# Moving the reciprocal root of a pre-norm behind the gate and up products in a split-precision decoder trunk

**Profile.** How to read it: one execution, slowest core, us unless ns; L and a number is a source line. 1 busy time by engine, 2 the same in 40 slices (tenths; PEclk the granted TensorE clock), 3 DMA queues, 4 the chain that set the end, 5 groups by cost and what they waited for, 6 DMA issues and landing times. The chain is left out here.

```text
span 1418.6 us, 17528 instructions; the slowest of 8 cores (1402.8 to 1418.6 us)
## 1 busy us (share of the span) xinstructions
PE 1317.4 (93%) x6970; PEld 1121.4 (79%) x6970; DVE 673.2 (47%) x1019; ACT 477.4 (34%) x841; POOL 171.8 (12%) x192
## 2 busy tenths in 40 slices
PE   4899999999999999999998878899997998978997
PEld 3688878778888888888887667688987786978997
DVE  3623333334342424242567773544343583466874
ACT  4312111111111111112146554443333353466773
POOL 0400000000110000000004462000003341120100
PEclk9999999999999999999999897899998695578999
DMA  6211133333451112121232442211025554455882
GB/s 193 50 45 51 39 72 70 65 70 68 110 156 45 45 45 60 30 60 45 60 89 75 134 63 82 80 49 54 31 88 169 174 170 163 129 169 174 288 260 82
DMA packets 49484, 138.42 MB, mean 98 GB/s; under 512 B 10075, under 2 KB 17933, under 8 KB 49331
## 3 DMA queue, kind: packets, MB, share of 16 engines
q1 hardware_dynamic: 31136, 109.07, 24.8%
q0 software_dynamic: 9696, 20.06, 7.1%
q10 hardware_dynamic: 8572, 8.16, 2.4%
HBM read 130.17 MB, written 9.75 MB: 99 GB/s over the span
## 5 line engine op out<-in xcount | busy, mean ns | idle before, releaser
L598 DVE TENSOR_TENSOR w_lo<-w_raw,w_hi 128x1024 fp32r<-128x1024 f32 (+1 forms) x209 | 261.6, 1258 | 197.7 <-ACT w_hi L592 196.1
L633 PE MATMUL ps<-h,w_hi 128*128 128x512 f32 (+3 forms) x864 | 340.6, 394 | 8.7 <-POOL h L707 6.7
L634 PE MATMUL ps<-h,w_hi 128*128 128x512 f32 (+3 forms) x864 | 338.7, 392 | 0.0
L635 PE MATMUL ps<-h,w_lo 128*128 128x512 f32 (+3 forms) x864 | 337.3, 390 | 0.0
L592 ACT ACTIVATE w_hi<-w_raw 128x1024 fp32r<-128x1024 f32 (+1 forms) x209 | 215.8, 1042 | 187.9 <-PE ps L635 176.8
L633 PEld LDWEIGHTS ps<-h,w_hi 128*128 128x128 f32 x864 | 164.0, 190 | 47.8 <-issue 9.4
L635 PEld LDWEIGHTS ps<-h,w_lo 128*128 128x128 f32 x864 | 163.9, 190 | 35.5
L634 PEld LDWEIGHTS ps<-h,w_hi 128*128 128x128 f32 x864 | 163.9, 190 | 35.1
L633 PE MATMUL ps<-u_hi,w_hi 128*128 128x512 f32 x352 | 138.6, 394 | 0.2 <-issue 0.2
L634 PE MATMUL ps<-u_lo,w_hi 128*128 128x512 f32 x352 | 137.8, 391 | 0.0
L635 PE MATMUL ps<-u_hi,w_lo 128*128 128x512 f32 x352 | 137.5, 391 | 0.0
(11 more groups left out here) (325 smaller groups left out, 1937.5 us busy)
## 6 DMA issues: line engine op xcount, KB each, us to landing
w_raw<-w_chunks SPq DMA_DIRECT2D x201, 512.0 KB, 4.4
acc<-x_t ACTq DMA_DIRECT2D x4, 1024.0 KB, 14.2
x_quarter<-x_t POOLq DMA_DIRECT2D x4, 1024.0 KB, 14.9
bias_rows<-bias_row POOLq DMA_DIRECT2D x3, 1024.0 KB, 45.0
w_raw<-w_chunks SPq DMA_DIRECT2D x8, 384.0 KB, 5.0
bias<-bias_rows POOLq DMA_DIRECT2D x8, 256.0 KB
cache_rows<-cache_b ACTq DMA_DIRECT2D x4, 384.0 KB, 3.4
bias<-bias_rows POOLq DMA_DIRECT2D x8, 160.0 KB
```

The source lines that it names most:

```text
L598: dve.tensor_tensor(lo_of[at][:, 0:w], raw_of[raw][:, 0:w], hi_of[at][:, 0:w].bitcast(F32), ALU.subtract).then_inc(w_lo_done, 1)
L633: pe.matmul(out, hi[:, n, :], r_hi, start=(n == 0), stop=False)
L634: pe.matmul(out, hi[:, n, :], r_lo, start=False, stop=False)
L635: last = pe.matmul(out, lo[:, n, :], r_hi, start=False, stop=(n == tiles - 1))
```

**Timings so far.**

| what | value |
|---|---|
| time, median of 3 runs | 1421.37 us (1418.85 to 1538.57) |
| profiled execution: its own time, span of the slowest core | 1420.39 us, 1418.6 us |
| spans of the 8 cores | 1402.8 to 1418.6 us |
| PE busy | 1317.4 us (93%) |
| DVE, ACT, POOL busy | 673.2 us (47%), 477.4 us (34%), 171.8 us (12%) |
| HBM traffic | 99 GB/s over the span |

**Computes.**

```python
def rmsnorm(x, g):
    xf = x.astype(jnp.float32)
    y = xf * lax.rsqrt(jnp.mean(jnp.square(xf), axis=-1, keepdims=True) + EPS)
    return (y * g.astype(jnp.float32)).astype(x.dtype)

def half_ffn(x, pre_g, post_g, w_gate, w_up, w_down):
    h = rmsnorm(x, pre_g)
    u = jax.nn.silu(h @ w_gate) * (h @ w_up)
    return x + 0.5 * rmsnorm(u @ w_down, post_g)

def layer_prompt(x, p, rel_bias):
    x = half_ffn(x, ffn1 ...)            # 1024 tokens, D_MODEL = 1024, D_FF = 2816
    h = rmsnorm(x, p['mix_pre_g'])       # projections, two attention branches
...
    x = merge_branches(x, o_a, o_b, ga, gb, p['mix_post_g'], p['w_proj_a'], p['w_proj_b'], p['w_out'])
    x = half_ffn(x, ffn2 ...)
```

**Modification.** In both feed-forwards x is multiplied by the gain alone, split into high and low parts and fed to the gate and up products. The reciprocal root of the token's mean square is found beside that and applied behind the product: for the first feed-forward VectorE multiplies the gate's result by it (gate_scale), ScalarE takes the Silu, GpSimd multiplies by it once more for the up product, and VectorE multiplies that with the up product. For the second GpSimd multiplies ahead of the Silu and again behind it. The squares of the first pre-norm are added over the 8 tiles by GpSimd, so that one ones matmul per quarter is left of eight, and these sums come behind the first gate product of each half. The second feed-forward's sum of squares (own_sum) comes behind its first up product. x is stored in DRAM as four quarters with 8 KB per partition in place of 1 KB pieces; its second quarter is loaded by SyncE's queue ahead of the weights.

```diff
@@ -135,13 +135,17 @@
 def schedule():
     s = [("start",)]
 
-    s += [("pre_square", 0), ("pre_square", 1), ("pre_sum", 0), ("pre_square", 2), ("pre_sum", 1), ("pre_high", 0),
-          ("pre_square", 3), ("pre_high", 1), ("pre_sum", 2), ("pre_sum", 3), ("pre_high", 2), ("pre_high", 3)]
+    s += [("pre_scale", 0), ("pre_square", 0), ("pre_high", 0), ("pre_scale", 1), ("pre_low", 0), ("pre_square", 1),
+          ("pre_high", 1), ("pre_low", 1)]
+    for q in (2, 3):
+        s += [("pre_scale", q), ("pre_square", q), ("pre_high", q), ("pre_low", q)]
 
     last = FFN_ITERS - 1
     for i in range(last):
         for f in (2 * i, 2 * i + 1):
-            s += [(kind, f, half) for half in range(2) for kind in ("gate1", "up1")]
+            for half in range(2):
+                s += [("gate1", f, half)] + ([("pre_sum", 2 * half), ("pre_sum", 2 * half + 1)] if f == 0 else [])
+                s += [("gate_scale", f, half), ("up1", f, half)]
             if 4 <= f < 5 + len(BIAS_PIECES):
                 s += [("bias", f - 4)]
...
     s += lagged("out") + [("own_norms", 0)]
+    s += [("own_scale",)]
     for f in range(F_TILES + 2):
         if f < F_TILES:
-            s += [("gate2", f), ("up2", f), ("silu2", f)]
+            s += [("gate2", f), ("up2", f)] + ([("own_sum",)] if f == 0 else []) + [("silu2", f)]
...
             act.activation(root[:, q % 2, :], src, ACT.Sqrt, bias=eps_c[:, 0:1], scale=1.0 / D
                            ).then_inc(emptied["act"], 1)
 
-        def dve_scale(dve, step):
+        def dve_recip_pre(dve, step):
             q = step[1]
...
-                                                op0=ALU.mult, op1=ALU.mult)
-            last.then_inc(normed, 1)
+            dve.reciprocal(rinv_all[:, quarter(q)], root[:, q % 2, :]).then_inc(recips, 1)
+
+        def dve_pre_scale(dve, q):
+            dve.wait_ge(x_in[q], 16)
+            dve.tensor_tensor(h_f[:, :, 1, quarter(q)], acc[:, :, quarter(q)],
+                              gains[:, 0, :].unsqueeze(2).broadcast_to([P, KD, QUART]), ALU.mult).then_inc(pre_scaled, 1)
 
         def act_square(act, q):
             act.wait_ge(x_in[q], 16)
             act.activation(xq[q][:, :, :], acc[:, :, quarter(q)], ACT.Square).then_inc(squares, 1)
 
+        def pool_pre_squares(pool, q):
+
+            pool.wait_ge(squares, q + 1)
+            for n, half in enumerate((4, 2)):
+                pool.tensor_tensor(xq[q][:, 0:half, :], xq[q][:, 0:half, :], xq[q][:, half:2 * half, :], ALU.add
+                                   ).then_inc(pre_tree, 1)
+                pool.wait_ge(pre_tree, 3 * q + n + 1)
+            pool.tensor_tensor(xq[q][:, 0, :], xq[q][:, 0, :], xq[q][:, 1, :], ALU.add).then_inc(pre_tree, 1)
+
         def act_high(act, q):
-            act.wait_ge(normed, q + 1)
-            act.activation(h[:, :, 0, quarter(q)], acc[:, :, quarter(q)], ACT.Copy).then_inc(h_hi_done, 1)
-
-        def low_part(eng, q, tiles, done):
-
-            eng.wait_ge(h_hi_done, q + 1)
-            eng.tensor_tensor(h[:, tiles, 1, quarter(q)], acc[:, tiles, quarter(q)],
-                              h[:, tiles, 0, quarter(q)].bitcast(F32), ALU.subtract).then_inc(done, 1)
+            act.wait_ge(pre_scaled, q + 1)
+            act.activation(h[:, :, 0, quarter(q)], h_f[:, :, 1, quarter(q)], ACT.Copy).then_inc(h_hi_done, 1)
+
+        def dve_pre_low(dve, q):
+
+            dve.wait_ge(h_hi_done, q + 1)
+            dve.tensor_tensor(h[:, :, 1, quarter(q)], h_f[:, :, 1, quarter(q)],
+                              h[:, :, 0, quarter(q)].bitcast(F32), ALU.subtract).then_inc(h_ready, 1)
 
         def wait_h(eng, count):
 
             eng.wait_ge(h_ready, count)
-            eng.wait_ge(h_ready_pool, count)
...
+            sp.dma_start(acc[:, :, quarter(1)], A["x_t"][1].rearrange("p (k t) -> p k t", k=KD)).then_inc(x_in[1], 16)
             for n in range(N_CHUNKS):
...
@@ -1448,7 +1463,7 @@
                     pool.wait_ge(S("ones_set"), 3)
                     pool.memset(rb[N_BUCKETS:N_BUCKETS + 1, :], 1.0).then_inc(S("rb_one"), 1)
                     pool.wait_ge(S("rb_one"), 1)
...
-                elif kind == "pre_high":
-                    low_part(pool, step[1], slice(DVE_TILES, KD), h_ready_pool)
...
                                        ).then_inc(xq_in[q], 16)
+                elif kind == "up1":
+                    _, f, half = step
+                    n = NTH[step]
...
+                    f = step[1]
+                    pool.wait_ge(on_rinv, 2)
+                    pool.wait_ge(emptied["dve"], PRODUCTS[step].empty)
+                    pool.tensor_tensor(g2[:, f % 4, :], g2[:, f % 4, :], rinv_x[:, :], ALU.mult).then_inc(g2_scaled, 1)
                 elif kind == "silu2":
                     f = step[1]
                     pool.wait_ge(g2_done, f + 1)
+                    pool.tensor_tensor(g2[:, f % 4, :], g2[:, f % 4, :], rinv_x[:, :], ALU.mult).then_inc(g2_scaled, 1)
...
-                    for q in range(4):
+                    for q in (0, 2, 3):
                         act.dma_start(acc[:, :, quarter(q)],
-                                      A["x_t"].rearrange("(k p) t -> p k t", p=P)[:, :, quarter(q)]).then_inc(x_in[q], 16)
...
+                elif kind == "gate_scale":
                     _, f, half = step
                     n = UPS.index(("up1", f, half))
-                    src = product(act, step, HALF)
-                    if n >= 2:
-                        act.wait_ge(emptied["dve"], PRODUCTS[UPS[n - 2]].empty)
-                    act.activation(gate_f[:, n % 2, :], src, ACT.Silu).then_inc(emptied["act"], 1)
+                    act.wait_ge(emptied["dve"], PRODUCTS["gate1", f, half].empty)
+                    act.activation(gate_f[:, n % 2, :], gate_f[:, n % 2, :], ACT.Silu).then_inc(gate_silu, 1)
...
-                        if not post:
-                            for k in range(KD):
-                                act.wait_ge(on_x, 1 + k // (KD // 2))
-                                act.activation(sq_own[:, k, :], x_own[:, k, :], ACT.Square).then_inc(on_sq, 1)
...
+                    for part in range(2):
+                        act.wait_ge(on_normed, 1 + part)
+                        act.activation(h4[:, OWN_HALVES[part], 0, :], y_f[:, OWN_HALVES[part], :], ACT.Copy
+                                       ).then_inc(on_hi, 1)
+                    for part in range(2):
+                        act.activation(sq_own[:, OWN_HALVES[part], :], x_own[:, OWN_HALVES[part], :], ACT.Square
+                                       ).then_inc(on_sq, 1)
+                elif kind == "own_sum":
+                    src = product(act, step, NO)
+                    act.activation(root_x[:, :], src, ACT.Sqrt, bias=eps_c[:, 0:1], scale=1.0 / D
...
-                    act.wait_ge(emptied["dve"], PRODUCTS["gate2", f].empty)
...
+                    n = UPS.index(("up1", f, half))
+                    src = product(dve, ("gate1", f, half), HALF)
+                    dve.wait_ge(recips, 2 * half + 2)
+                    if n >= 2:
+                        dve.wait_ge(emptied["dve"], PRODUCTS[UPS[n - 2]].empty)
+                    dve.tensor_tensor(gate_f[:, n % 2, :], src, rinv_all[:, half * HALF:(half + 1) * HALF], ALU.mult
+                                      ).then_inc(emptied["dve"], 1)
                 elif kind in ("post_sum", "mix_sum"):
                     dve_row_sum(dve, step)
                 elif kind == "post_row":
@@ -1821,7 +1862,7 @@
                     _, f, half = step
                     n = NTH[step]
                     src = product(dve, step, HALF)
-                    dve.wait_ge(emptied["act"], PRODUCTS["gate1", f, half].empty)
+                    dve.wait_ge(gate_scaled, n + 1)
...
-                                dve.tensor_tensor(h4[:, at, 1, :], y_f[:, at, :], h4[:, at, 0, :].bitcast(F32),
-                                                  ALU.subtract).then_inc(h4_ready, 1)
+                            dve.wait_ge(on_post, 2 * n + part + 1)
+                            dve.tensor_tensor(x_own[:, at, :], x_own[:, at, :], y_f[:, at, :], ALU.add).then_inc(on_x, 1)
+                elif kind == "own_scale":
+                    for part in range(2):
+                        at = OWN_HALVES[part]
+                        dve.wait_ge(on_x, part + 1)
+                        dve.tensor_tensor(y_f[:, at, :], x_own[:, at, :], gains[:, 4, at].unsqueeze(2)
+                                          .broadcast_to([P, KD // 2, NO]), ALU.mult).then_inc(on_normed, 1)
+                    for part in range(2):
+                        at = OWN_HALVES[part]
+                        dve.wait_ge(on_hi, part + 1)
+                        dve.tensor_tensor(h4[:, at, 1, :], y_f[:, at, :], h4[:, at, 0, :].bitcast(F32),
+                                          ALU.subtract).then_inc(h4_ready, 1)
+                elif kind == "own_sum":
+                    dve.wait_ge(emptied["act"], PRODUCTS[step].empty)
```

(65 more changed lines are left out.)

51 lines of the change are left out of this document (28 added, 23 removed).

**Predicted.** TensorE was taken to bound the kernel, busy 93% of the span, with idle time at two norms to win. 16 + 3 - 4 - 1 = 14 us gave 1407 us, 8 times in 10 within 1397 to 1419.

**Outcome.** The edit cost 0.92% of the run time.

The changed kernel takes 1431.67 us (median), the kernel before 1419.03 us beside it: the ratio is 1.0092, with a 95% interval of 1.0076 to 1.0107. The change makes the kernel about 13 us slower. Forecast were 1407 us. In some executions, of every kernel here, the cores of one die run at a lower granted clock and the time is some per cent longer (up to 1517.92 us for the changed kernel); the ratios and their intervals leave these out.

A forecast was written before the change was run, and what follows sets the result against it.

The forecast's parts named there:

- The step of the prediction that failed: Turn to attention and second feed-forward: crowded engines, VectorE idle only 0.57 us, two more GpSimd multiplications; 4 us lost together.
- the turn to attention: From first feed-forward to attention: VectorE and GpSimd both crowded; part of 4 us lost together with the second feed-forward.
- The start: First norm, before the first gate product: less work ahead of it, 16 us net won.
- 24 us and 17 us saved: First gate product: starts at about 24 us if x lands earlier, instead of 41.43 us; 17 us saved.
- ScalarE's passes: At the start: four square passes (7.4 us), one weight split (1), a low part (2.4), giving first product at about 26 us.
- the second wait: At the start: the wait on GpSimd's low part, up to 3.6 us, goes too.
- a lower clock behind the idle start: First products start on an engine that was idle: 3 us taken back from the start's gain.
- the norm ahead of the second feed-forward: Path from x to first product needs about 3.5 us, but eight sum matmuls move among the products; 3 us net won.
- The rival: GpSimd, blocked ahead of five bias DMAs, holds VectorE and weight splits some 10 us each; 1455 us; slower by over 2%: 0.04.
- the 1 us: Gate's scaling queues behind GpSimd's bias DMAs, but TensorE has eight banks and split weights to go on with; 1 us lost.

**Why the prediction was wrong.**

The forecast was 1407 us, 14 us won; measured were 13 us lost.

**The main cause is a ring of waits in the second feed-forward, and it was not in the sum as one.** The root was given to GpSimd between VectorE's add of the gate and ScalarE's Silu. ScalarE works in order, so until GpSimd is done it stands there 1.62 us per f and doesn't split the next weights; VectorE waits for that split, and its next gate add comes behind the low part. Once round is 4.36 us, where TensorE needs 3.70 for its products. For the first ten of the 22 f TensorE keeps its 3.7 us, as weights split ahead are left; over the rest it takes 4.0 and then 4.3 to 4.4 us, some 7.5 us more together. Gate and up took 93.1 us instead of 83.6, and 85.7 with the ring opened: 7.4 us are the ring's, 1.9 are sum matmuls that moved there. With the Silu and what hangs on it one f later, every operation kept, the stage took 85.7 us and the kernel 1415.15 us against 1431.67; with the second feed-forward put back alone it took 1418.35 us. The step of the prediction that failed is this one: it put 4 us of loss on the second feed-forward and the turn to attention together, where the second feed-forward alone lost some 16 us, measured against the kernel with the Silu one f later. It had looked at the right place, but asked how much idle time VectorE has (0.57 us beside a split) and how much work comes on. That is not what decides: one of GpSimd's three operations taken away left the stage at 93.5 us, and a multiplication added to VectorE itself did no harm (85.7 us).

**The ring was too long by 0.66 us, and GpSimd's multiplication had grown by 0.8.** The second multiplication of the same 128x130 shape takes 0.42 to 0.47 us; the first takes 1.26 to 1.31, as VectorE starts the weights' low part (1319.13 to 1320.34 us) just ahead of it. The multiplication ends at 1320.62, 0.28 us after VectorE is done, and VectorE's low part takes no longer than alone. The Trainium skill, page SBUF — State Buffer, section "SBUF: two separate sides", says that a VectorE instruction with two SBUF inputs and a GpSimd one that reads SBUF share a pair of ports by an exclusive lock, and that the later one blocks until the other has ended. The trace agrees in who waits for whom; as 0.28 us are less than the 0.42 of an undisturbed multiplication, it does not show that GpSimd did nothing before. That the ring would be harmless with an undisturbed multiplication (4.36 - 0.8 = 3.6 us) is arithmetic on these rows; no run changed that alone.

**The down products paid a second time.** They took 49.1 us instead of 40.4 (47.8 to 49.3 on the eight cores). With no lead left the last u of the chain comes late: TensorE waits 3.15 us for it at 1373 us, and its clock falls to its lower level, as the windows of core 4 show (window, length, PE busy, PEld, DVE, ACT, POOL, PEclk, DMA share, GB/s); the first row is of the kernel before, the others of the changed kernel.

```profile
1365.00:1380.00 15.00, 15.00 (x132) 15.00 (x131) 11.18 (x13) 11.45 (x21) 0.00 (x0) 1.00 0.74 210
...
1365.00:1372.00 7.00, 4.61 (x38) 4.31 (x37) 4.61 (x8) 4.79 (x11) 3.03 (x6) 0.97 0.80 283
1372.00:1378.00 6.00, 4.29 (x17) 3.91 (x18) 4.37 (x8) 4.11 (x8) 1.87 (x3) 0.50 0.52 154
1378.00:1384.00 6.00, 6.00 (x38) 6.00 (x38) 4.12 (x5) 2.47 (x4) 0.00 (x0) 0.68 0.89 314
1384.00:1390.00 6.00, 6.00 (x54) 6.00 (x54) 3.46 (x4) 5.80 (x12) 0.00 (x0) 1.00 0.61 207
```

In the last row TensorE does 54 matmuls in 6 us, 9 in each, about as before the change. In the first row of the changed kernel, with a wait in it, it does 38 where 63 would go; in the next two, with the rest of the wait and a granted clock of 0.50 (the 1.2 GHz level) and 0.68, 17 and 38 in the place of 54. The 78 that are missing are 8.7 us. In every kernel whose gate and up stage kept its pace the down products took 40.5 us. The prediction had nothing of this. TensorE's waits in the three rows come to 4.0 us, so some 4.7 of the 8.7 us are the lower clock's.

**The start: 16 us net were forecast, 2.4 to 6.2 us came** (2.4 on core 4, at the first sum of the post-norm near 740 us). The first product moved from 40.3 to 36.3 us on core 4, by 3.9 to 7.1 us on the eight cores; I had counted on 24 us and 17 us saved. Three things were missed. First, I summed ScalarE's passes, but VectorE sets the end there: two scalings, two weight low parts and two low parts of h, one after another from 18.04 us to 36.19 us, with hardly a gap. Second, GpSimd's additions of the squares run beside it and stretch its operations: with the squares summed on TensorE the first product started at 30.25 us. Third, x was taken to land earlier in its longer rows, and on core 4 it landed at 18 us where ScalarE had begun on it at 15. Its first quarter no longer comes alone: in the first 6 us ScalarE's queue moved 0.11 MB, 0.59 MB before, while SyncE's queue, now with the second quarter ahead of the weights, moved 0.64 MB. That this delays the first quarter is not shown; no run changed it alone.

The smaller terms of the start: the second wait, for which I had up to 3.6 us, shrank on core 4 by 0.6 us only (2.09 to 1.47). Three us were taken back for a lower clock behind the idle start. The first matmuls do come 0.43 us apart and the later ones 0.23, but so they did in the kernel before, with a granted clock of 0.51 from 41.0 to 44.4 us: the first 24 took 6.95 us before and 7.26 after, so 0.3 us were lost and not 3. (For the changed kernel's own slow stretch the view reads 1.00; its first record of the clock is at 40.4 us, where the pace rises.)

**At the norm ahead of the second feed-forward the size was about right.** Three us net were forecast; the path from the last out product to the first gate product shrank from 13.5 to 9.4 us, and the sum matmuls that moved among the products take 1.9 us: 2.2 net.

**The turn to attention was seen, but too small.** For it and the ring together I had 4 us; it alone took 5.1. The last gate's multiplication queues on GpSimd behind the low parts of the new tokens, VectorE stands at the up product, and TensorE idles (timeline of the changed kernel, core 4).

```profile
762.94 4.55 POOL L837 TENSOR_TENSOR h<-x_quarter,h 128x6 fp32r<-128x6 f32 x2
767.45 1.25 POOL L1510 TENSOR_TENSOR gate_f<-gate_f,rinv_columns 128x512 f32<-128x512 f32 x1
...
768.80 0.69 DVE L1868 TENSOR_TENSOR u_f<-ps,gate_f 128x512 f32<-128x512 f32 x1 [2.98 <-issue]
...
769.59 0.47 PE L641 MATMUL ps<-u_hi,w_hi 128*128 128x512 f32 x1 [3.04 <-issue]
773.06 0.77 PE L641 MATMUL ps<-u_hi,w_hi 128*128 128x512 f32 x1 [1.68 <-DVE acc L1880]
```

With that multiplication ahead of the low parts 2.5 of the 5.1 us came back. The rest is about the idle time that TensorE still has there, 2.97 us for 0.23 before the change; that the added scaling makes it, by holding ScalarE's weight split up, is what the rows suggest and no run shows.

**The rival came half true, and cost nothing.** It had GpSimd, blocked ahead of five bias DMAs, hold VectorE and stop the kernel for some 10 us each (1455 us; 1407 and 50 would be 1457). GpSimd does stand still, 37.67 us before the last of them, and the gate's multiplication comes right behind:

```profile
374.82 1.10 POOL L1482 DMA_DIRECT2D bias_rows<-bias_row  x1 [37.67 <-issue]
375.95 1.30 POOL L1510 TENSOR_TENSOR gate_f<-gate_f,rinv_columns 128x512 f32<-128x512 f32 x1
```

VectorE stands at the up product for it three times, 11.7, 13.9 and 14.3 us. But TensorE is busy for all of the 540 us from 200 to 740 us in both traces, so the eight banks and the split weights last that long, and the 1 us that I had set down for it was not lost.

**What to carry to other kernels.**

When work is moved off the path to an engine with time to spare, follow the ring through all engines' program orders and add it up, rather than comparing busy shares: an operation of half a microsecond that an in-order engine has to wait for delays all that stands behind it, here the splitting of the next weights. If TensorE's own period is shorter than the ring, put the waiting step one iteration later; here that gave back 16 us with the same operations. A ring that is too long need not show at once: look at the end of a stage, where the lead is used up. Price a GpSimd operation at what it takes beside VectorE's, and a new wait of TensorE at more than its length when its clock falls behind it.

**What the runs showed of the hardware.**

- GpSimd and VectorE slow each other in both directions: a GpSimd multiplication of 128x130 took 0.42 to 0.47 us alone and 1.26 to 1.31 beside a weight low part; a low part of 128x1024 on VectorE took 1.22 us alone and up to 3.35 beside GpSimd's additions, and two scalings of 128x2048 took 4.49 and 6.65 us.
- Around TensorE's wait of 3.15 us, which ended at 1373.2 us on core 4, the granted clock was at its lower level (0.50) from 1371.6 to 1381.8 us; each of the other cores has the same wait and such a stretch of 6.8 to 10.2 us there. Before the change the clock read 1.00 throughout the down products.
- Longer rows in DRAM did not make the packets of x longer. In the first 6 us all are still under 2 KB (DMA queues, core 4, changed kernel); before the change ScalarE's queue had 581 packets for 0.59 MB, 1 KB each as well. The tile's side of the transfer lies in runs of 1 KB in both (256 tokens of 4 bytes):

```profile
DMA packets 728, 0.75 MB, mean 124 GB/s; under 512 B 0, under 2 KB 728, under 8 KB 728
```

The Trainium skill, page DMA: Bandwidth & Descriptors, section "Why a DMA increments its semaphore by 16 and not by 1", says that a descriptor moves one contiguous run; by that the shorter side would set the packets, and this trace agrees: 0.75 MB in 728 packets is 1 KB each.
